# Output projections: waits for gates and modulation rows at their use, two-column shift logits, first expert loads later

**Trace summary.** One profiled execution on the slowest core, in us unless ns is written; L12 is line 12 of the kernel. 1 busy time (PEld: TensorE's weight loads), 2 busy tenths in 40 slices (PEclk: granted clock), 3 DMA queues, 4 the chain that ended last, 5 costly groups with the idle time before them and its releaser, 6 DMA issues.

```text
span 1013.6 us, 27530 instructions
## 1 busy us (share of the span) xinstructions
PE 878.2 (87%) x12298; PEld 651.2 (64%) x12298; DVE 412.8 (41%) x649; ACT 192.9 (19%) x385; POOL 318.8 (31%) x345
## 2 busy tenths in 40 slices
PE   4699977757959999999999577998799999999982
PEld 2599954437935677777776434696466777777762
DVE  1479989661364322112122652134613221211355
ACT  1454156440220101001000022122000000100101
POOL 3337824210014243443542112001233334334131
PEclk9799989967979999999999878999799999999996
DMA  9994639993178999999999798013799999999951
GB/s 362 318 364 133 244 131 376 398 381 153 42 293 317 410 415 415 415 417 414 414 407 411 284 316 315 0 43 149 289 391 401 400 412 419 414 412 417 412 172 62
DMA packets 82680, 317.68 MB, mean 313 GB/s; under 512 B 15971, under 2 KB 34807, under 8 KB 57904
## 3 DMA queue, kind: packets, MB, share of 16 engines
q1 hardware_dynamic: 59840, 272.12, 68.0%
q0 software_dynamic: 17120, 40.78, 11.0%
q10 hardware_dynamic: 5648, 3.75, 1.2%
HBM read 305.35 MB, written 22.71 MB: 324 GB/s over the span
## 4 chain that ended last, share of the span: by engine, by line
PE 71%; DMA 11%; DVE 8%; ACT 3%; issue 3%; POOL 1%; ACTq 1%; SPq 0%; DVEq 0%; POOLq 0%
PE ps L687 70%; DMA wrow<-wcd 2%; DMA raw<-in_w_mod 2%; DMA raw<-in_w_in_even 2%; DMA h<-ysl,die 1%; DMA raw<-in_w_fnet 1%; DMA raw<-in_w_out_even 1%; DMA ysl<-yrow,stab 1%; DMA par<-modd 1%; DVE y L1835 1%; ACTq L1183 1%; PE ps L745 1%; DVE share L1813 1%; DVE tmp L1605 0%; DVE y L1613 0%
## 5 line engine op out<-in xcount | busy, mean ns | idle before, releaser
L687 PE MATMUL ps<-wring,xT 128*32 128x256 f32 x6144 | 339.9, 380 | 5.9 <-DVE xT L1788 3.4
L687 PEld LDWEIGHTS ps<-wring,xT 128*32 128x32 f32 x6144 | 238.6, 110 | 101.4 <-issue 4.5
L687 PE MATMUL ps<-wring,hT 128*32 128x256 f32 x3072 | 172.5, 379 | 1.9 <-issue 1.9
L641 POOL DMA_INDIRECT ysl<-yrow,stab x84 | 84.1, 1001 | 252.0 <-ACT yrow L1359 225.7
L687 PEld LDWEIGHTS ps<-wring,hT 128*32 128x32 f32 x3072 | 120.7, 110 | 47.5 <-issue 2.8
L1795 DVE TENSOR_TENSOR hid<-ps,sg 128x384 f32<-128x384 f32 x32 | 17.8, 555 | 286.0 <-ACT sg L1353 286.0
L687 PE MATMUL ps<-H,hTh 128*128 128x256 f32 x336 | 100.4, 299 | 0.0
L687 PE MATMUL ps<-H,hTl 128*128 128x256 f32 x336 | 98.4, 293 | 0.0
L687 PE MATMUL ps<-L,hTh 128*128 128x256 f32 x336 | 98.1, 292 | 0.0
L633 POOL DMA_INDIRECT xg<-xs,stab x84 | 86.0, 1024 | 37.5 <-issue 32.7
L1353 ACT ACTIVATE sg<-ps 128x384 f32<-128x384 f32 x32 | 15.7, 491 | 339.8 <-PE ps L687 339.8
(11 more groups left out here) (268 smaller groups left out, 891.2 us busy)
## 6 DMA issues: line engine op xcount, KB each, us to landing
wring<-in_w_gate_exp SPq DMA_DIRECT2D x64, 1024.0 KB, 11.6
wring<-in_w_up_exp SPq DMA_DIRECT2D x64, 1024.0 KB, 14.2
wring<-in_w_down_exp SPq DMA_DIRECT2D x64, 1024.0 KB, 15.7
raw<-in_w_mod SPq DMA_DIRECT2D x48, 1024.0 KB, 10.2
raw<-in_w_in_even SPq DMA_DIRECT2D x10, 1024.0 KB, 15.3
par<-modd POOLq DMA_DIRECT2D x10, 1024.0 KB, 12.4
raw<-in_w_out_even SPq DMA_DIRECT2D x4, 1024.0 KB, 12.7
raw<-in_w_fnet SPq DMA_DIRECT2D x4, 1024.0 KB, 13.0
```

The costliest lines, as they stand in the source:

```text
L641: pool.indirect_dma_start(out=ysl4, out_offset=bass.IndirectOffsetOnAxis(ap=stab[:, 16 * s + e:16 * s + e + 1], axis=0), in_=yrow3[:, s, : ...
L687: return nc.tensor.matmul(out, a, b, start=start, stop=stop)
```

**Starting point.**

| | us |
|---|---|
| median of 3 runs | 1015.89 (1015.28 to 1018.81) |
| span of the profiled execution | 1013.6 |
| TensorE matmul busy | 878.2 (87%) |
| VectorE busy | 412.8 (41%) |
| ScalarE busy | 192.9 (19%) |
| GpSimd busy | 318.8 (31%) |
| chain that ended last | TensorE 71%, DMA 11%, VectorE 8% |

**Reference program.**

```python
y_p = y_p + g1p[:, None, :] * op          # op: output projection of the mixer
y_s = y_s + g1s[:, None, :] * os_
h = modulate(rms_norm(y, norm2_g[l]), sh2, sc2)      # h * (1 + scale) + shift, a pair for each of two conditions
g_prob = jax.nn.softmax(x @ w_rg + b_rg)             # router: 4 groups, then 4 experts of the group
e_logits = x @ w_re + b_re
hid = jax.nn.silu(x @ w_gate) * (x @ w_up)           # for each of 16 experts
y = y + g2 * hid @ w_down
```

**Change tried.** VectorE makes `mc2` and `wr2` before it waits for the gates, and waits for `par` only at its first use, after unit 0. The shift logits are computed with the two shift columns (one per condition) as a stationary operand of two columns, 8 matmuls into 2 partitions; VectorE copies these to `shl`, and after the third block two matmuls with a repeated identity column spread them over 128 partitions. SyncE waits until the modulation rows of layer 0 have landed before it issues the first expert load of layer 0. Several semaphores are merged, and the convolution's end is waited for directly, not by a memset in between.

```diff
@@ sync
             for j in range(4):
                 load(ring(WOUT + j), wout[:, :, 256 * j:256 * j + 256], k=8)
+            sp.wait_ge(s_par, 32)
             for l in range(2):
@@ tensor, project
                         if j == 0 and t == 1:
                             pe.wait_ge(s_wr2, l + 1)
+                            for k in range(8):
+                                last = mm(ps[0:2, 3, 64:84], mc2[:, k:k + 25:24], wr[:, k, :], k == 0, k == 7)
+                            last.then_inc(s_cbp, 1)
+                        if j == 0 and t == 2:
+                            pe.wait_ge(s_shl, l + 1)
                             for cond in range(2):
-                                for k in range(8):
-                                    last = mm(ps[:, 3, 64 + 20 * cond:84 + 20 * cond],
-                                              mc2[:, 24 * cond + k:24 * cond + k + 1].to_broadcast([128, 128]), wr[:, k, :],
-                                              k == 0, k == 7)
+                                last = mm(ps[:, 3, 104 + 20 * cond:124 + 20 * cond],
+                                          cst[0:2, C_ID + cond:C_ID + cond + 1].to_broadcast([2, 128]), shl[0:2, :], True, True)
                             last.then_inc(s_cbp, 1)
@@ tensor, layer 0
-                    pe.wait_ge(s_conv, 1)
+                    pe.wait_ge(s_tap, 3 * TAPS)
@@ vector, project
-                dve.wait_ge(s_gate, 16 if g0 == WOUT else 48)
                 l = 0 if g0 == WOUT else 1
-                dve.wait_ge(s_par, 32 + 64 * l)
                 dve.wait_ge(s_wrin, 32 * (l + 1))
...
                 last.then_inc(s_wr2, 1)
+                dve.wait_ge(s_cbp, 2 * l + 1)
+                nc.vector.tensor_copy(shl[0:2, :], ps[0:2, 3, 64:84]).then_inc(s_shl, 1)
+                dve.wait_ge(s_gate, 32 * l + 16)
                 for j in range(4):
...
                     dve.wait_ge(s_yc, 4 * l + j + 1)
+                    if j == 0:
+                        dve.wait_ge(s_par, 32 + 64 * l)
                     nc.vector.tensor_tensor(h[:, 0, c0], y[:, 0, c0], par[:, 1, 0, c0], ALU.mult)
...
                     if j == 0:
-                        dve.wait_ge(s_cbp, l + 1)
-                        nc.vector.tensor_tensor(cb[:], ps[:, 3, 64:104].rearrange("p (c w) -> p c w", c=2),
+                        dve.wait_ge(s_cbp, 2 * l + 2)
+                        nc.vector.tensor_tensor(cb[:], ps[:, 3, 104:144].rearrange("p (c w) -> p c w", c=2),
```

More of the change, by code:

```diff
@@ L240, in build @@
         cb = place("cb", 40, f32, [2, 20], over=o_lnb + 2304)
+        shl = place("shl", 20, over=o_lnb + 2464)
         o_lamv = at[0]
@@ L282, in build @@
         s_cst, s_small, s_yin, s_cT = sem("consts_in"), sem("small_in"), sem("y_in"), sem("cond_in")
-        s_bmod = sem("bias_in")
-        s_sil, s_cz = sem("cond_silu"), sem("cond_zero")
-        s_mrow, s_mst, s_par = sem("mod_row"), sem("gate_stored"), sem("par_in")
+        s_bmod = sem("bias_in_then_gate_stored")
+        s_sil = sem("cond_zero_then_silu")
+        s_mrow, s_par = sem("mod_row"), sem("par_in")
         s_yx, s_mtp, s_mcol = sem("x_in"), sem("mod_transposed"), sem("mod_columns")
@@ L297, in build @@
         s_w, s_wtp, s_wT, s_pv, s_o = sem("weights"), sem("w_transposed"), sem("w_T"), sem("pv"), sem("o_out")
-        s_lam, s_rso, s_on = sem("lam_dots_then_exps"), sem("o_rstd"), sem("o_normed")
+        s_lam, s_rso, s_on = sem("lam_dots_then_exps"), sem("o_rstd_then_z_rstd"), sem("o_normed")
         s_tap, s_prod, s_ptap = sem("taps_added"), sem("tap_products"), sem("tap_products_added")
-        s_conv, s_ztp, s_zv, s_rsz, s_zn, s_zs = (sem("conv_done"), sem("z_transposed"), sem("z_var"), sem("z_rstd"),
-                                                 sem("z_normed"), sem("z_silu"))
+        s_ztp, s_zv, s_zn, s_zs = sem("z_transposed"), sem("z_var"), sem("z_normed"), sem("z_silu")
         s_yo, s_y = sem("proj_added"), sem("y_ready")
@@ L304, in build @@
         s_mfin, s_mcT, s_wr2 = sem("set_made"), sem("set_transposed"), sem("router_scaled")
-        s_cbp, s_cb = sem("shift_logits"), sem("logit_offsets")
+        s_cbp, s_shl, s_cb = sem("shift_logits_then_spread"), sem("shift_logits_copied"), sem("logit_offsets")
         s_yc, s_yt, s_yT, s_sqc = sem("y_chunk"), sem("y_transposed"), sem("y_T"), sem("sq_chunk")
@@ L314, in build @@
         s_yev, s_ysc = sem("y_evac"), sem("y_scattered")
-        s_iota, s_oh = sem("slots_in"), sem("slots_of_tokens")
+        s_iota, s_oh = sem("slots_and_dft_in"), sem("slots_of_tokens")
         s_ga, s_gu = [sem(f"pair_gathered{t}") for t in range(TB)], sem("pair_used")
         s_wcol, s_wrow, s_oc = sem("late_columns_then_pairs_zero"), sem("late_rows"), sem("late_added")
-        s_dft, s_s1, s_Pa, s_Pd, s_s2 = sem("dft_in"), sem("dft_stage1"), sem("P_act"), sem("P_dve"), sem("dft_stage2")
+        s_s1, s_Pa, s_Pd, s_s2 = sem("dft_stage1"), sem("P_act"), sem("P_dve"), sem("dft_stage2")
         s_fh, s_fl = sem("f_hi"), sem("f_lo")
@@ L600, in _ @@
                         pool.dma_start(modd[0, cond, 2, :].rearrange("(j n) -> j n", j=4),
-                                       quads(mrt[:, 2, :], cond)).then_inc(s_mst, 16)
-                    pool.wait_ge(s_mst, 32)
+                                       quads(mrt[:, 2, :], cond)).then_inc(s_bmod, 16)
+                    pool.wait_ge(s_bmod, 160)
                     load_gate(0)
@@ L607, in _ @@
                     pool.wait_ge(s_zv, 3)
-                    root(small[:, 57:60], small[:, 48:54].rearrange("p (t s) -> p s t", s=2)[:, 1, :], small[:, 60:63], 1.0, 3, s_rsz)
+                    root(small[:, 57:60], small[:, 48:54].rearrange("p (t s) -> p s t", s=2)[:, 1, :], small[:, 60:63], 1.0, 3, s_rso)
                 finish(2 * l + 1)
@@ L674, in _ @@
                     pool.wait_ge(s_gu, 1)
-                    pool.dma_start(dftt[:], dft).then_inc(s_dft, 16)
+                    pool.dma_start(dftt[:], dft).then_inc(s_iota, 16)
                     pool.wait_ge(s_y, 2)
@@ L788, in project @@
                 last.then_inc(s_lg, 1)
-            pe.wait_ge(s_sil, 1)
+            pe.wait_ge(s_sil, 2)
             for q in range(4):
@@ L928, in _ @@
                     pe.wait_ge(s_pev, 9)
-                    pe.wait_ge(s_dft, 16)
+                    pe.wait_ge(s_iota, 32)
                     def stage1(q):
@@ L1167, in _ @@
             act.wait_ge(s_cT, 32)
-            act.wait_ge(s_cz, 1)
+            act.wait_ge(s_sil, 1)
             nc.scalar.activation(cS[:, :, 0:2].rearrange("p k c -> p c k"), cT[:], ACT.Silu).then_inc(s_sil, 1)
@@ L1460, in route @@
                                         op0=ALU.add, op1=ALU.mult))
-            dve.wait_ge(s_iota, 16 * (l + 1))
+            dve.wait_ge(s_iota, 32 * l + 16)
             for e in range(2):
@@ L1626, in project @@
                         rest(g0 + SPL)
-            nc.vector.memset(cS[:], 0.0).then_inc(s_cz, 1)
+            nc.vector.memset(cS[:], 0.0).then_inc(s_sil, 1)
             nc.vector.memset(wcol[:], 0.0)
@@ L1723, in _ @@
                         taps(FIRST + (3 * TAPS - FIRST) * u // 12, FIRST + (3 * TAPS - FIRST) * (u + 1) // 12)
-                    dve.wait_ge(s_tap, 3 * TAPS)
-                    nc.vector.memset(rt[:, 718:719], 0.0).then_inc(s_conv, 1)
                     for t in range(TB):
@@ L1741, in _ @@
                     dve.wait_ge(s_zv, 3)
-                    dve.wait_ge(s_rsz, 1)
+                    dve.wait_ge(s_rso, 2)
                     for t in range(TB):
```

**Effect.** Change in run time: -2.3%.

The changed kernel takes 992.21 us (median of 4 runs, 991.55 to 995.86) beside 1017.35 us for the kernel before (4 runs with those already shown). The ratio is 0.9773, 95% interval 0.9748 to 0.9799: between 20 and 26 us are gone. The prediction was 1000.0 us with a range from 995.5 us, so the direction held and the size did not: the gain is some 23 us by the ratio (the two medians differ by 25.1 us), not 15.7 us.

What follows compares the result with a forecast made beforehand. The prediction took TensorE to set the end of both output projections, so shortening unit 0 moves everything behind it. Savings of 13.4 us in layer 0 plus layer 1's terms summed to 15.7 us: 1000.0 us, range 995.5 to 1006.0.

Steps and rivals of the forecast that it cites:

- Idle time in layer 0: Output projection, layer 0: TensorE's idle 7.1 us, waiting for scaled router weights before the third block, goes entirely.
- The price of a thin pass: Shift-logit products, unit 0: sixteen remaining passes and spread cost 2.1 us, saving 4.7 us in layer 0, 1.5 in layer 1.
- The clock behind the thin stretch: Third block of unit 0: higher granted clock gives back 1.6 us in layer 0, on average 0.8 us in layer 1.
- The later expert loads cost nothing: Expert stream, layer 0: five slots fill within some 15 us of the rows' landing; the seventh load waits for the last unit anyway.
- lost in the expert stage: Strongest opposing case: the held-back expert stream sets the expert stage's end, layer 0's gain is lost, time about 1014 us.

**Why the forecast had the direction right and the gain too small.**

The measured gain, about 23 us (ratio 0.9773, interval 0.9748 to 0.9799), has two causes of like size, both in unit 0, the first unit of the output projections: the small products for the router's shift logits have a stationary operand of two columns instead of 128, and TensorE's wait of 7.1 us for the scaled router weights in layer 0 is gone. Each was measured by leaving it out. With the 128-column products put back and the rest of the change kept, the kernel took 1003.8 us instead of 992.2 us. With VectorE's waits for the gates and the modulation rows put back ahead of the router weights, the early expert loads put back as well, and only the two-column products kept, it took 1004.1 us. The two losses, 11.6 and 11.9 us, come to about the whole gain, so little is left for the merged semaphores and the direct wait for the convolution, which no run undid alone. The time from unit 0's first matmul to VectorE's first gate multiply, by the traces, in us:

| kernel | layer 0 | layer 1 |
|---|---|---|
| before | 27.3 | 15.5 |
| moved wait and later loads, wide products | 16.9 | 15.6 |
| two-column products, early waits and loads | 20.6 | 9.7 |
| the whole change | 12.2 | 9.7 |

The two sums of before and after differ by 21.0 us, of the 22.7 us between the profiled spans. The other 1.7 us are a net of differences of both signs outside the units 0 (unit 0 of layer 0 starts 1.6 us later, the second layer's chain of expert matmuls is 1.7 us shorter); their cause stays open.

The forecast summed to 15.7 us. Of the 5.3 us by which the units 0 gave more, 3.2 us are the price of the small products, 0.6 us the clock behind them in layer 1, and 1.4 us the clock ahead of them in layer 1. In the kernel before, those products make a stretch of 32 passes (two to a product, each with 20 moving columns) between the second and third block of unit 0; it is called the thin stretch.

**Idle time in layer 0: right.** The forecast was that TensorE's 7.1 us of waiting for the scaled router weights go, since these need no modulation rows. They went. It named the moved wait as the reason, and that wait does it alone; so do the later expert loads. With the wait put back and the loads late the kernel took 992.8 us, since the modulation rows landed 7.8 and 9.5 us after their issue and VectorE waited 0.27 us. With the loads early and the wait moved it took 990.9 us, since the rows, 18.6 us after their issue, still landed just before their first use. Either edit removes the wait, and both together are no faster than either.

**The price of a thin pass: the step that failed.** The forecast took 0.11 us for each of the sixteen remaining passes, the price of the 128-column ones, and so 2.1 us with the spread. The two-column passes took 0.49 us in all, 0.031 us each, and the spread, 0.54 us behind the unit, cost nothing: from unit 0's first gate multiply to unit 3's, layer 0 took 31.87 us before and 31.86 us after. So the thin stretch gave 6.85 - 0.49 = 6.4 us in layer 0 instead of 4.7 us, and 3.49 - 0.49 = 3.0 us in layer 1 instead of 1.5 us. What sets the price of such a pass is the number of columns of its stationary operand, not the repetition of one column: sixteen passes of the identity's 128 contiguous columns, added behind the others, took 1.81 us, 0.113 us each. The Trainium skill states this on the page "TensorE: Matmul & The Clock Gate", section "LDWEIGHTS (loading the stationary operand)": a weight load takes the number of its columns divided by 1.2 in nanoseconds, whatever the rows, so 107 ns for 128 columns. The trace agrees at a granted clock of 1.00, with 0.109 to 0.113 us a pass; at 0.50 a pass took 0.214 us (6.85 / 32), twice that formula, and the measurement decides. The same page of the Trainium skill, section "Wait — 56ns, not 53.3ns?", has a floor of about 25 ns from the start of one matmul to the next however few its moving columns. The trace agrees: 112 two-column passes took 2.91 us, 26 ns each.

**The clock behind the thin stretch: right size in layer 0, half of the reason.** The forecast was that without the idle time the third block of layer 0 runs at full clock again, 1.6 us; it gained 4.80 - 3.25 = 1.55 us. But the removed idle time alone does not do it. With the wide products back and no idle time, the third block took 5.58 us at a granted clock of 0.50. With the idle time back and the short products it took 4.36 us at 0.70. So the clock was low behind either one, and both had to go. Behind sixteen 128-column passes without idle time, the length that the forecast had counted, the block ran at full clock (3.22 us at 1.00). In layer 1, where nothing waits, the clock fell behind the 3.49 us of wide passes alone (third block 4.66 us at 0.63), and the change gave 1.41 us there, for which the forecast had 0.8 us on average.

**The later expert loads cost nothing: right.** The seventh load follows the end of the projection, which came 13.6 us earlier, and the gain of layer 0 was not lost in the expert stage: the stretch from the end of the projection's last unit to the first layer's steady expert matmuls took 72.1 us before and 73.0 us after. With the early loads put back and the rest kept it took 72.8 us, so the later loads do not explain the 0.9 us.

**One term that the forecast did not have stays open.** In layer 1 the first two blocks, ahead of the thin stretch and with the same instructions before them, took 7.34 us at a granted clock of 0.77 before and 5.95 us at 1.00 after. The low clock showed in both profiled kernels with wide products and in none of the six with two-column products, but what links it to products that come later in the program was not found, and with two executions against six it may be a coincidence. It is 1.4 of the 21.0 us.

**What to carry to other kernels.**

Price a small matmul with few moving columns (20 here) by the columns of its stationary operand: put the operand with few columns on that side, compute once into few partitions, and spread the result by a small matmul more. When a wait on a transfer is moved behind work that doesn't need it and the transfer is also given a free path, look whether one of the two is enough; here either was. A thin stretch costs more than its own length where the clock falls behind it, so read the granted clock of the block after it too.

**What the runs showed of the hardware that was not expected.**

TensorE was busy throughout the 3.49 us of 32 wide passes with 20 moving columns, at a granted clock of 1.00, and the clock was at 1.2 GHz for most of the block behind them (4.66 us at 0.63 and 4.72 us at 0.64 in layer 1 of two kernels). In layer 0 of the kernel with the wide products put back it fell within the stretch (3.99 us at 0.87), with no idle time in unit 0 ahead of it. Behind half as many, 1.81 us, and behind 2.91 us of 112 two-column passes, the block ran at 2.4 GHz (3.22 and 3.25 us at 1.00, in both layers). So a busy engine is not by itself an engine at full clock. What tells these cases apart, be it the length of the stretch, the columns of its passes or something else, was not settled.
